# Sample attention with key positions on partitions, key pages laid out by the host, and suffix sums by TensorE

## The chip, the core and the metric

The kernel runs on one core of a Trainium2 chip. Its engines are TensorE (PE, with its weight loads shown as PEld), VectorE (DVE), ScalarE (ACT), GpSimd (POOL) and SyncE (SP), which works as a DMA queue here; 16 DMA engines move data between HBM and SBUF. The metric is device time in microseconds, the median of the runs.

## The reference

One inference step of a two-layer decoder trunk for a prompt of 256 tokens and eight sequences ("samples") of eight new tokens each. All is float32. What matters here is one part of layer 0: stick-breaking attention of the eight samples, each over 1024 past positions in eight pages of 128 and its own eight new positions, 12 heads of 64. Cut to it:

```
z = einsum('bqhd,bkhd->bhqk', q, k) * scale + bias      # k: 1024 paged + 8 new
valid = k_pos < q_pos
log_keep = where(valid, log_sigmoid(-z), 0)
after = cumsum(log_keep, reverse=True) - log_keep       # sum over later positions
wts = where(valid, exp(log_sigmoid(z) + after), 0)
out = einsum('bhqk,bkhd->bqhd', wts, v)
```

With softplus(z) = max(z, 0) + log(1 + exp(-|z|)), the weight is exp(z minus the sum of softplus(z) over this and all later positions), which is how both kernels compute it. The pages come through `page_table`, from `cache_sb_k` and `cache_sb_v`.

## The kernel before

The program is a row of stages with barriers between them: setup, the ada modulation, the input projection of layer 0 (`ab_in`), the pool mixer, attention of the prompt (`attp`), attention of the samples (`stage_attend_sample`, tiles named `atts_`), the output projection (`ab_out`), a PEER expert mixer, then layer 1 (input projection, convolution, `scan`, `state`, `gate`, output projection) and a second PEER mixer. A matmul written in the program names the stationary operand first (it is loaded as weights) and the moving one second. In float32 a written matmul shows in the trace as two entries and two weight loads; a transpose shows as one.

`stage_attend_sample` works through the eight sequences one by one, with the 96 pairs of head and query as rows (R = 96, on partitions) and positions along the free dimension.

- Pool (L900) gathers eight key pages `kp` and eight value pages `vp` per sequence, one indirect DMA for a page of 128 rows of 3,072 bytes. There is one buffer of each. The order is keys 0, keys 1, values 0, then keys b, values b−1 (L908 to L914). A key gather waits until the pages of the sequence before have been transposed, a value gather until the value matmuls of the sequence before are done.
- TensorE's `front(b)` transposes each page in two halves of three 128x128 pieces (L922, L926), which ACT (L984) and DVE (L1035) copy to `kT`. Then it makes the logits: 12 matmuls of 512 columns, with the queries `qb` (128x96) stationary (L934), and six of 8 columns for the new positions (L938).
- ACT adds the bias (L990, L993), DVE the mask of the new positions (L1039), ACT does Abs, Exp, Ln (L997 to L1001), DVE the softplus (L1044), a reversed scan over the 1,032 positions (L1046) and the subtraction (L1048), and ACT the last exponential (L1005).
- TensorE's `back(b)` transposes the weights (L948, L950), ACT copies them to `wT`, and TensorE multiplies them with the values: weights stationary (128x96), 384 columns of values moving, 16 matmuls and two for the new positions (L959, L960). Every head gets the product of all heads' values, so DVE masks it (L1055) and six matmuls fold it (L964) into `y_ab` (L1057).
- The order on TensorE is `front(0)`, then `front(b)`, `back(b-1)` in a hardware loop, then `back(7)`.

Two stages that the change leaves alone show shapes like the new ones. In `state`, L1502 has 128x128 weights and moves 8 columns, 16 written matmuls in a row (32 entries); L1511 has 64x128 weights and moves 128; L1497 are transposes. In `scan`, L1289 and L1302 come in groups of four written matmuls (eight entries), at 128x128 for the prompt and 64x64 for the samples.

Of the kernel before, what the change touches and what calls it, by code (L numbers as in the profile page):

```python
# [128 lines left out]
def apart(eng, sem):  # L129


    eng.wait_ge(sem, 1)
# [7 lines left out]
def stage_setup(nc, m, a):  # L140

    with Stage(nc, "setup") as s:
# [3 lines left out]
        hsel = s.sb("hsel", [96, HB, SQ])  # L146
# [11 lines left out]
        hz = s.sem("hsel_ready")  # L158
        with nc.Block() as block:
# [18 lines left out]
            def _(pool):  # L178
# [12 lines left out]
                for dst, src in ((m.upto_s, m.upto), (m.after_s, m.after), (m.seq_s, m.ones)):  # L191
# [11 lines left out]
                hm = m.headmask[:].rearrange("p (h d) -> p h d", d=HD)  # L203
                link(pool.memset(m.headmask[:], 1.0))
                link(pool.affine_select(out=hm, in_=hm, compare_op=ALU.is_ge, fill=0.0,
                                        base=0, pattern=[[-SQ, HB], [0, HD]], channel_multiplier=1))
                link(pool.affine_select(out=hm, in_=hm, compare_op=ALU.is_ge, fill=0.0,
                                        base=SQ - 1, pattern=[[SQ, HB], [0, HD]], channel_multiplier=-1))

                link(pool.memset(hsel[:], 1.0))  # L210
                link(pool.affine_select(out=hsel[:], in_=hsel[:], compare_op=ALU.is_gt, fill=0.0,
                                        base=0, pattern=[[-SQ, HB], [-1, SQ]], channel_multiplier=1))
                link(pool.affine_select(out=hsel[:], in_=hsel[:], compare_op=ALU.is_ge, fill=0.0,
                                        base=SQ - 1, pattern=[[SQ, HB], [0, SQ]], channel_multiplier=-1))
                pool.nop().then_inc(hz, 1)
# [23 lines left out]
            def _(dve):  # L239
# [3 lines left out]
                dve.tensor_reduce(m.qsel[:], m.ident[0:96, 0:96].rearrange("p (h q) -> p q h", q=SQ), AX.X, ALU.add).then_inc(vecd.sem, 1)  # L243
                dve.wait_ge(hz, 1)
                link = chained(dve, vecd)
                vecd.n = 2
                link(dve.tensor_reduce(m.far_s[:], hsel[:].rearrange("p h j -> p j h"), AX.X, ALU.add))
                link(dve.tensor_scalar(m.far_s[:], m.far_s[:], 1.0, -FAR, ALU.subtract, ALU.mult))
# [562 lines left out]

def stage_attend_sample(nc, m, a):


    R = HB * SQ
    pr = m.proj
    pos = pr[:].rearrange("p c t -> p (c t)")
    CH = D_B // P
    with Stage(nc, "atts") as s:
        pt_i = s.sb("pt_i", [P, NSEQ * PAGES], I32)  # L820
        pt_f = s.sb("pt_f", [P, NSEQ * PAGES])
        rows = s.sb("rows", [P, NSEQ * PAGES], U32)
        kcol = s.sb("kcol", [P, PAGES], U32)
        vcolx = s.sb("vcolx", [P, PAGES], U32)
        bias = s.sb("bias", [R, 1])
        kp = s.sb("kp", [P, PAGES, D_B])
        vp = s.sb("vp", [P, PAGES, D_B])
        kT = s.sb("kT", [P, CH, PAST])
        vnew = s.sb("vnew", [SQ, NSEQ, D_B])
        qb = s.sb("qb", [P, CH * 112])  # L830
        z = s.sb("z", [R, ZK])
        e = s.sb("e", [R, ZK])
        sp_ = s.sb("softplus", [R, ZK])
        su = s.sb("suffix", [R, ZK])
        zero = s.sb("zero", [R, ZK])
        wT = s.sb("wT", [P, PAGES * R])
        wTn = s.sb("wTn", [SQ, R])
        om = s.sb("om", [R, D_B])
        psk = [s.bank(f"psk{i}") for i in range(2)]
        psz = [s.bank(f"psz{i}") for i in range(2)]  # L840
        psm = s.bank("psm")
        psw = s.bank("psw")
        pso = [s.bank(f"pso{i}") for i in range(2)]
        loaded = s.sem("loaded")
        looked = Count(s.sem("rows_step"))
        kcoled = s.sem("kcol_ready")
        vcoled = s.sem("vcol_ready")
        kin, vin = m.paged[0:PAGES], m.paged[PAGES:2 * PAGES]
        kturn = s.sem("k_turned", opened=True)
        kkept = s.sem("k_kept_act", opened=True)  # L850
        kkept2 = s.sem("k_kept_dve", opened=True)
        qset = s.sem("q_set")
        cleared = s.sem("cleared")
        scored = s.sem("scored", opened=True)
        biased = s.sem("biased", opened=True)
        masked = s.sem("masked")
        actd = s.sem("act_step")
        logged = s.sem("logged")
        softp = s.sem("softplus_ready", opened=True)
        scanned = s.sem("scanned")  # L860
        expo = s.sem("exponent_ready")
        weighed = s.sem("weights_ready")
        wturn = s.sem("weights_turned", opened=True)
        wkept = s.sem("weights_kept", opened=True)
        mixed = s.sem("mixed", opened=True)
        kept = s.sem("outputs_masked", opened=True)
        folded = s.sem("outputs_turned", opened=True)
        done = s.sem("outputs_kept", opened=True)
        with nc.Block() as block:
            @block.sync  # L870
            def _(sp):
                sp.dma_start(pt_i[:], a["page_table"].rearrange("b g -> (b g)").unsqueeze(0).broadcast_to([P, NSEQ * PAGES])).then_inc(loaded, 16)
# [1269 lines left out]
```

## Time and profile before

| | |
|---|---|
| median of 3 runs | 3415.54 us (3414.5 to 3427.53) |
| the profiled execution | 3408.59 us, its span 3406.8 us |
| busy share of the span | PE 78%, PEld 41%, DVE 45%, ACT 20%, POOL 29% |
| granted TensorE clock, mean | 0.877 of 2.4 GHz |
| sample attention in the span | 412.85 to 767.1 us |

Starts in the rows are microseconds from the span's start. PE's busy time is that of its matmul entries, which overlap. The granted clock of a stretch is 1.0 at 2.4 GHz and 0.50 at 1.2 GHz. The entry behind an arrow names what ended the idle time before.

### The profile page before, as it was taken

Reading aid. Unit: us, or ns where it says so; the run is one execution under the profiler, and the core shown is the slowest. Engines: PE = TensorE matmul, PEld = TensorE weight load, DVE = VectorE, ACT = ScalarE, POOL = GpSimd, SP = SyncE. Lnnn points to the kernel's source line nnn. Section 1 sums busy time; section 2 is a strip of 40 time slices with the busy share of each in tenths; the row PEclk is TensorE's granted clock in tenths of the full one; section 3 lists DMA queues with packets and bytes.
Section 4 is the critical chain, followed back from the end, with each engine's and each line's share of the span. In section 5 each row is a group of like instructions: output and inputs, shape, how many; then the busy total and the mean of one; then the engine's idle time right before and its main releaser. Section 6 shows DMA issues by size and latency. Waiting matters only on the chain. (4 is left out here: it accounts for less than half of the span.)

```text
span 3406.8 us, 25784 instructions
## 1 busy us (share of the span) xinstructions
PE 2666.7 (78%) x8145; PEld 1410.6 (41%) x8145; DVE 1542.0 (45%) x3743; ACT 697.5 (20%) x1550; POOL 994.5 (29%) x859
## 2 busy tenths in 40 slices
PE   7877778887867778777788958986857777877776
PEld 2353244445622333333336747864543333333333
DVE  0112222221276667767631434133146666666663
ACT  1113333321211212222111122120121211211211
POOL 0000043320044444444420033200014444444441
PEclk9988889898989888989989968558979989888998
DMA  6435354423299999999963301423249999999994
GB/s 215 147 101 197 106 180 153 157 96 99 83 412 414 404 395 396 409 407 419 412 276 93 120 21 38 111 62 99 81 176 405 413 407 402 399 390 400 414 407 176
DMA packets 219164, 859.75 MB, mean 252 GB/s; under 512 B 16484, under 2 KB 98877, under 8 KB 137102
## 3 DMA queue, kind: packets, MB, share of 16 engines
q0 software_dynamic: 102400, 721.47, 53.1%
q1 hardware_dynamic: 116673, 137.21, 12.6%
q8 instruction: 39, 0.64, 0.1%
q14 instruction: 52, 0.43, 0.0%
HBM read 845.50 MB, written 13.18 MB: 252 GB/s over the span
## 5 line engine op out<-in xcount | busy, mean ns | idle before, releaser
L1849 POOL DMA_INDIRECT exp_uv<-in_peer_uv_dram,expert x640 | 771.7, 1206 | 1331.9 <-PE exp_acc L1880 819.4
L1879 PE MATMUL exp_acc<-exp_uv,exp_diag 128*128 128x512 f32 x1280 | 744.9, 666 | 404.2 <-ACT exp_diag L1896 403.7
L1930 DVE CUSTOM_DVE_ANT_0 exp_uv<-exp_uv,htok 128x1024 f32<-128x1024 f32 x640 | 772.0, 1226 | 500.1 <-DMA exp_uv<-in_peer_uv_dram,expert 491.5
L1880 PE MATMUL exp_acc<-exp_uv,exp_diag 128*128 128x512 f32 x1280 | 709.2, 638 | 0.0
L1879 PEld LDWEIGHTS exp_acc<-exp_uv,exp_diag 128*128 128x128 f32 x1280 | 253.7, 209 | 795.7 <-ACT exp_diag L1896 531.2
L1880 PEld LDWEIGHTS exp_acc<-exp_uv,exp_diag 128*128 128x128 f32 x1280 | 266.4, 208 | 351.8 <-issue 351.8
L1888 ACT ACTIVATE exp_act<-exp_dots 128x4 f32<-128x4 f32 x160 | 32.9, 205 | 1180.2 <-DVE exp_dots L1930 1180.2
L1896 ACT ACTIVATE exp_diag<-ident,exp_w 128x128 f32<-128x128 f32 x640 | 201.8, 386 | 0.0
L501 PE MATMUL ssd_in_ps<-hT,ssd_in_w 128*128 128x320 f32 x640 | 174.9, 437 | 10.4 <-ACT hT L398 10.4
L501 PE MATMUL peer_q_ps<-hT,peer_q_w 128*128 128x320 f32 x512 | 142.9, 443 | 20.8 <-ACT hT L398 20.8
L501 PEld LDWEIGHTS ssd_in_ps<-hT,ssd_in_w 128*128 128x128 f32 x640 | 122.9, 192 | 62.5 <-issue 12.7
L501 PEld LDWEIGHTS peer_q_ps<-hT,peer_q_w 128*128 128x128 f32 x512 | 99.7, 195 | 64.0 <-issue 25.0
L900 POOL DMA_INDIRECT atts_vp<-in_cache_sb_v_dram,atts_vcolx x64 | 62.4, 975 | 155.4 <-PE atts_pso L960 136.0
L959 PE MATMUL atts_pso<-atts_vp,atts_wT 128*96 128x384 f32 x256 | 94.6, 523 | 6.3 <-ACT atts_wT L1009 5.1
L501 PE MATMUL ab_in_ps<-hT,ab_in_w 128*128 128x320 f32 x320 | 88.4, 440 | 10.4 <-ACT hT L398 10.4
L288 PE MATMUL attp_psr<-attp_w,cT 128*9 128x512 f32 x192 | 88.9, 617 | 9.0 <-DMA attp_w<-in_ada_w_dram 5.0
L501 PE MATMUL ssd_out_ps<-y_ssd,ssd_out_w 128*128 128x320 f32 x256 | 70.6, 439 | 32.3 <-DMA ssd_out_w<-in_ssd_w_out_dram 32.3
L288 PE MATMUL ada_psr<-ada_w,cT 128*9 128x512 f32 x192 | 85.3, 603 | 11.8 <-DMA ada_w<-in_ada_w_dram 11.8
L934 PE MATMUL atts_psz<-atts_kT,atts_qb 128*96 128x512 f32 x192 | 87.7, 615 | 7.2 <-DVE atts_kT L1035 6.5
L501 PEld LDWEIGHTS ab_in_ps<-hT,ab_in_w 128*128 128x128 f32 x320 | 61.9, 194 | 36.9 <-issue 12.3
L900 POOL DMA_INDIRECT atts_kp<-in_cache_sb_k_dram,atts_kcol x64 | 60.9, 952 | 42.8 <-PE atts_psk L926 24.8
L501 PEld LDWEIGHTS ssd_out_ps<-y_ssd,ssd_out_w 128*128 128x128 f32 x256 | 49.4, 193 | 53.5 <-issue 33.8
(402 smaller groups left out, 2646.7 us busy)
## 6 DMA issues: line engine op xcount, KB each, us to landing
ada_w<-in_ada_w_dram SPq DMA_DIRECT2D x12, 2048.0 KB, 7.9
attp_w<-in_ada_w_dram SPq DMA_DIRECT2D x12, 2048.0 KB, 7.8
ssd_in_w<-in_ssd_w_in_dram SPq DMA_DIRECT2D x20, 1024.0 KB, 5.3
peer_q_w<-in_peer_wq_dram SPq DMA_DIRECT2D x16, 1024.0 KB, 5.4
ab_in_w<-in_ab_w_in_dram SPq DMA_DIRECT2D x10, 1024.0 KB, 5.1
exp_uv<-in_peer_uv_dram,expert POOLq DMA_INDIRECT x640, 9.2
out_ssm_sample_dram<-state_hd SPq DMA_DIRECT2D x8, 1024.0 KB, 5.2
ssd_out_w<-in_ssd_w_out_dram SPq DMA_DIRECT2D x4, 2048.0 KB, 8.3
```

The source lines that it names most:

```text
L288: ins = pe.matmul(bank[0:NCOND, :], self.m.cT[:, c, :], self.wt[k][:, c, :], start=(c == 0), stop=(c == KC - 1))
L501: ins = pe.matmul(ps[k][j][:, 0:T], wt[k][:, c, j * P:(j + 1) * P], src[:, c, :], start=(c == 0), stop=(c == kcn - 1))
L900: pool.indirect_dma_start(pages[:, j, :], None, table, bass.IndirectOffsetOnAxis(ap=col[:, j:j + 1], axis=0)).then_inc(land[j], 16)
L934: ins = pe.matmul(psz[half][0:R, :], qb[:, c * R:(c + 1) * R], kT[:, c, half * 512:(half + 1) * 512], start=(c == 0), stop=(c == CH - 1))
L959: pe.matmul(pso[half][0:R, 0:384], wT[:, j * R:(j + 1) * R], vp[:, j, cols], start=(j == 0), stop=False)
L1849: pool.indirect_dma_start(slot(g)[:], None, table, bass.IndirectOffsetOnAxis(ap=experts[:, g:g + 1], axis=0)).then_inc(landing(g)[0], 16)
L1879: pe.matmul(acc[t % 2][0][:], diag[g % (2 * GRP)][:], slot(g)[:, D:D + 512], start=False, stop=False, skip_group_check=True)
L1880: pe.matmul(acc[t % 2][1][:], diag[g % (2 * GRP)][:], slot(g)[:, D + 512:2 * D], start=False, stop=False, skip_group_check=True).then_inc( ...
L1888: act.activation(act4[:, i % 2, :], dots[:, i % 2, :], ACT.Gelu).then_inc(acted, 1)
L1896: act.mul(diag[g % (2 * GRP)][:], m.ident[:], w4[:, i % 2, k:k + 1]).then_inc(diagd, 1)
L1930: dve.tensor_tensor_reduce(slot(g)[:, 0:D], slot(g)[:, 0:D], m.htok[:, t, :], 1.0, 0.0, ALU.mult, ALU.add, dots[:, i % 2, k:k + 1]).then_i ...
```

## The change

The sample attention is turned over: positions lie on partitions, pairs of head and query along the free dimension.

- The host lays out the key cache anew (`cache_kT`): in each page the 128 channels of a chunk come first, then chunk and position. A key page arrives with channels on partitions, so it isn't transposed on the chip. The gathers keep their size, number and order on Pool.
- `score(b)`: for each page and each of six chunks (two heads) the piece of the page is stationary (128x128) and the 16 columns of the two heads' queries move. The new keys are taken from the projection of all eight sequences (64 columns stationary), with a mask for the positions of other sequences. The result is positions by 96 for nine blocks, in two PSUM banks.
- DVE makes the logits (scale, bias, mask), ACT does Abs, Exp, Ln over 864 columns of 128 partitions. DVE makes the softplus, and eight adds of 96 columns, each waiting for the one before, give for each block the sum over later blocks (`later`).
- `suffix(b)`: the sum over later positions in a block by a matmul with the triangular matrix `onward`, plus a matmul with ones over `later`: four matmuls of 480 or 384 columns.
- `mix(b)`: the pieces of the value pages are stationary (128x128) and 16 columns of weights move: 54 matmuls. The result has the form of `yT`; two DVE copies take it.
- z, the weights and the output bank have two buffers; keys and values still have one each. All loops are written out. The order on TensorE is score 0; then for each b: score b+1, suffix b, mix b−1; then mix 7.
- In setup, the masks `far_s`, `headmask` and `qsel` and the DVE steps that wait for them give way to `onward` and `far_t`.

The core of the diff (removed: the bodies of `front`, `back` and of the loops on ACT and DVE shown above):

```diff
+    def fetch_keys(self, pool, b):
+        table = self.a["cache_kT"].rearrange("g p c k -> (g p) (c k)")
+        for j in range(PAGES):
+            if b:
+                pool.wait_ge(self.kread, PAGES * (b - 1) + j + 1)
+            pool.indirect_dma_start(self.kp[:, j, :], None, table,
...
+    def fetch_values(self, pool, b):
+        table = self.a["cache_sb_v"].rearrange("n g p h d -> (n g p) (h d)")
+        if b:
+            pool.wait_ge(self.mixed, b)
+        for j in range(PAGES):
+            pool.indirect_dma_start(self.vp[:, j, :], None, table,
...
+    def score(self, pe, b):
+        W = 2 * SQ
+        if b == 0:
+            pe.wait_ge(self.opset, 4)
+        for j in range(PAGES):
+            pe.wait_ge(self.kin[j], 16 * (b + 1))
+            if b and j in (0, 5):
+                pe.wait_ge(self.zset, 3 * (b - 1) + (1 if j == 0 else 3))
+            half, jj = (0, j) if j < 5 else (1, j - 5)
+            for c in range(self.CH):
+                o = jj * self.COLS + c * W
+                ins = pe.matmul(self.psz[half][:, o:o + W], self.kp[:, j, c * P:(c + 1) * P], self.qb[:, b, c * W:(c + 1) * W], start=True, stop=True)
+            ins.then_inc(self.kread, 1)
+        for c in range(self.CH):
+            o = 3 * self.COLS + c * W
+            ins = pe.matmul(self.psz[1][0:TS, o:o + W], self.m.proj[:, 8 + c, TP:T], self.qb[:, b, c * W:(c + 1) * W], start=True, stop=True)
+        ins.then_inc(self.scored, 1)
+
+    def suffix(self, pe, b):
+        pe.wait_ge(self.tailed, 9 * b + 9)
+        for half, (lo, hi) in enumerate(self.cuts):
+            if b:
+                pe.wait_ge(self.expo, 2 * (b - 1) + half + 1)
+            pe.matmul(self.psu[half][:, 0:hi - lo], self.m.onward[:], self.sp_[:, lo:hi], start=True, stop=False)
+            pe.matmul(self.psu[half][:, 0:hi - lo], self.m.ones[:], self.later[:, lo:hi], start=False, stop=True).then_inc(self.summed, 1)
+
+    def mix(self, pe, b):
+        W = 2 * SQ
+        w, o = self.w[b % 2], self.pso[b % 2]
+        pe.wait_ge(self.weighed, b + 1)
+        if b >= 2:
+            pe.wait_ge(self.done, 2 * (b - 1))
+        for c in range(self.CH):
+            for j in range(PAGES):
+                if c == 0:
+                    pe.wait_ge(self.vin[j], 16 * (b + 1))
+                pe.matmul(o[:, c * W:(c + 1) * W], self.vp[:, j, c * P:(c + 1) * P], w[:, j * self.COLS + c * W:j * self.COLS + (c + 1) * W],
+                          start=(j == 0), stop=False)
+            ins = pe.matmul(o[:, c * W:(c + 1) * W], self.vnew[:, c * P:(c + 1) * P],
+                            w[0:TS, PAGES * self.COLS + c * W:PAGES * self.COLS + (c + 1) * W], start=False, stop=True)
+        ins.then_inc(self.mixed, 1)
...
+        for g in range(7, -1, -1):
+            dve.tensor_tensor(self.later[:, g * cols:(g + 1) * cols], self.later[:, (g + 1) * cols:(g + 2) * cols],
+                              self.sp_[:, (g + 1) * cols:(g + 2) * cols], ALU.add).then_inc(self.tailed, 1)
+            dve.wait_ge(self.tailed, 9 * b + 8 - g)
...
+                t.fetch_keys(pool, 0)
+                t.fetch_keys(pool, 1)
+                for b in range(NSEQ):
+                    t.fetch_values(pool, b)
+                    if b + 2 < NSEQ:
+                        t.fetch_keys(pool, b + 2)
...
+                t.score(pe, 0)
+                for b in range(NSEQ):
+                    if b + 1 < NSEQ:
+                        t.score(pe, b + 1)
+                    t.suffix(pe, b)
+                    if b:
+                        t.mix(pe, b - 1)
+                t.mix(pe, NSEQ - 1)
...
+    k = np.asarray(inputs["cache_sb_k"])
+    inputs["cache_kT"] = k.reshape(k.shape[1], PAGE, D_B // P, P).transpose(0, 3, 2, 1)
```

## Rows read from the trace of the kernel before

**Rows 1.** Busy time by stretch: PE, PEld, DVE, ACT, POOL, granted clock, DMA share, GB/s.
```profile
412.85:767.10 354.25, 295.36 (x1128) 154.12 (x1128) 89.40 (x138) 104.67 (x160) 127.24 (x147) 0.89 0.44 143
```

**Rows 2.** Timeline of setup: start, us, engine, line, operation, idle before and releaser.
```profile
9.16 7.35 PE L230 MATMUL setup_psx<-ident,setup_xrow 128*128 128x128 f32 x24 [9.16 <-DMA setup_vrow<-in_ssd_conv_w_dram]
...
9.65 0.17 DVE L248 TENSOR_SCALAR far_s<-far_s 96x8 f32<-96x8 f32 x1
```

**Rows 3.** Timeline of TensorE where one sequence of the sample attention ends.
```profile
537.13 0.88 PE L960 MATMUL atts_pso<-atts_vnew,atts_wTn 8*96 x2
...
538.65 1.41 PEld L964 LDWEIGHTS atts_pso<-qsel,atts_om 96*128 96x128 f32 x12 [1.29 <-DVE atts_om L1055]
538.65 1.51 PE L964 MATMUL atts_pso<-qsel,atts_om 96*128 96x8 f32 x12 [0.65 <-DVE atts_om L1055]
...
540.01 0.52 PE L922 MATMUL atts_psk<-ident,atts_kp 128*128 128x128 f32 x3
```

**Rows 4.** Instructions on one tile: duration ns min/median/max, first and last start.
```profile
L964 PE MATMUL atts_pso<-qsel,atts_om x96: 256/256/361, 497.4 to 766.5; 96*128 96x8 f32 x96
```

**Rows 5.** Waits, 497 to 745 us: us in total, times, longest.
```profile
POOL atts_vp L900 <- PE atts_pso L960: 136.0, 7, 26.1
```

**Rows 6.** Instructions on the tiles of the logits, DVE.
```profile
L1039 DVE TENSOR_TENSOR atts_z<-atts_z,far_s x8: 161/164/165, 449.9 to 729.8; 96x8 f32<-96x8 f32 x8
...
L1046 DVE TENSOR_TENSOR_SCAN atts_suffix<-atts_softplus,atts_zero x8: 2303/2304/2304, 455.9 to 735.8; 96x1032 f32<-96x1032 f32 x8
```

**Rows 7.** Timeline of TensorE in the state stage.
```profile
2130.49 6.99 PE L1502 MATMUL state_psO<-xbc,state_hT 128*128 x32 [0.88 <-ACT state_hT L1525]
...
2144.53 3.77 PE L1497 MATMUL state_psT<-ident,state_h 128*128 128x128 f32 x16
2149.15 4.19 PE L1502 MATMUL state_psO<-xbc,state_hT 128*128 x32 [0.85 <-ACT state_hT L1525]
2153.28 7.19 PE L1511 MATMUL state_psN<-state_bm,xes 64*128 x32
...
2218.53 5.21 PE L1502 MATMUL state_psO<-xbc,state_hT 128*128 x32 [0.89 <-ACT state_hT L1525]
```

**Rows 8.** Busy time by stretch in the state and the scan stage, columns as in Rows 1.
```profile
2130.00:2137.00 7.00, 6.51 (x31) 6.52 (x31) 0.00 (x0) 0.23 (x1) 3.82 (x2) 0.50 0.56 152
2137.00:2146.00 9.00, 9.00 (x42) 8.75 (x42) 3.04 (x5) 0.31 (x1) 0.00 (x0) 0.50 0.00 0
...
2080.00:2086.00 6.00, 5.82 (x72) 5.31 (x71) 3.65 (x9) 2.07 (x5) 2.72 (x5) 1.00 0.01 3
2086.00:2090.00 4.00, 4.00 (x44) 3.67 (x42) 2.39 (x6) 0.79 (x3) 1.53 (x3) 0.67 0.00 0
```

**Rows 9.** Timeline of TensorE in the scan stage, groups of four 64x64 matmuls.
```profile
2084.53 0.63 PE L1302 MATMUL scan_psY<-xdt,scan_dec 64*64 64x64 f32 x8
...
2088.65 1.06 PE L1302 MATMUL scan_psY<-xdt,scan_dec 64*64 64x64 f32 x8
```

**Rows 10.** Timeline of TensorE, the 12 score matmuls of two sequences.
```profile
438.12 10.51 PE L934 MATMUL atts_psz<-atts_kT,atts_qb 128*96 128x512 f32 x24 [0.69 <-ACT atts_kT L984]
...
551.31 12.23 PE L934 MATMUL atts_psz<-atts_kT,atts_qb 128*96 128x512 f32 x24 [0.96 <-DVE atts_kT L1035]
```

**Rows 11.** Timeline of Pool: a first key gather, a first and a last value gather.
```profile
509.97 0.97 POOL L900 DMA_INDIRECT atts_kp<-in_cache_sb_k_dram,atts_kcol  x1 [2.46 <-PE atts_psk L926]
...
538.82 0.97 POOL L900 DMA_INDIRECT atts_vp<-in_cache_sb_v_dram,atts_vcolx  x1 [18.93 <-PE atts_pso L960]
...
547.60 0.94 POOL L900 DMA_INDIRECT atts_vp<-in_cache_sb_v_dram,atts_vcolx  x1 [0.30 <-issue]
```

**Rows 12.** The first key page: its gather, its first use, and all key gathers' landing.
```profile
422.32 1.17 POOL L900 DMA_INDIRECT atts_kp<-in_cache_sb_k_dram,atts_kcol  x1 [0.94 <-issue]
...
426.56 0.87 PE L922 MATMUL atts_psk<-ident,atts_kp 128*128 128x128 f32 x3 [16.37 <-DMA atts_kp<-in_cache_sb_k_dram,atts_kcol]
...
DMA to landing us min/median/max: 3.5/4.4/4.7
```

More of the change, by code:

```diff
@@ L879, in _ @@
-                vc_ = a["cache_sb_v"].rearrange("n g p h d -> (n g p) (h d)")
-                link = chained(pool, looked)
-                pool.wait_ge(loaded, 48)
-                link(pool.tensor_copy(pt_f[:], pt_i[:]))
-                link(pool.tensor_scalar(pt_f[:], pt_f[:], float(PAGE), m.rowid[:, 0:1], ALU.mult, ALU.add))
-                link(pool.tensor_copy(rows[:], pt_f[:]))
-                def fetch(b, col, coled, land, table, pages, used, per):
-                    first = isinstance(b, int) and b == 0
-                    if not first:
-                        past = value_of(pool, (b - 1) * 16 + 16)
-                        apart(pool, loaded)
-                        for j in range(PAGES):
-                            pool.wait_ge(land[j], past)
-                    pool.tensor_copy(col[:], rows[:, ds(b * PAGES, PAGES)]).then_inc(coled, 1)
-                    after, past = value_of(pool, b + 1), value_of(pool, b * per + OPEN)
-                    apart(pool, loaded)
-                    pool.wait_ge(coled, after)
-                    pool.wait_ge(used, past)
-                    for j in range(PAGES):
-                        pool.indirect_dma_start(pages[:, j, :], None, table, bass.IndirectOffsetOnAxis(ap=col[:, j:j + 1], axis=0)).then_inc(land[j], 16)
@@ L1003, in weights @@
-                def weights(b):
-                    act.wait_ge(expo, b + 1)
-                    act.activation(z[:], z[:], ACT.Exp).then_inc(weighed, 1)
-                    act.wait_ge(mixed, OPEN + b * 2)
-                    for g in range(2):
-                        act.wait_ge(wturn, OPEN + b * 2 + 1 + g)
-                        act.copy(wT[:, 4 * g * R:4 * (g + 1) * R], psw[:, 0:4 * R]).then_inc(wkept, 1)
-                        if g == 0:
-                            act.copy(wTn[:], psw[0:SQ, 4 * R:5 * R]).then_inc(wkept, 1)
@@ L1013, in _ @@
-                keys(0)
-                with act.Fori(0, NSEQ - 1) as b:
-                    logits(b)
-                    keys(b + 1)
-                    weights(b)
-                logits(NSEQ - 1)
-                weights(NSEQ - 1)
+                t.soften(act, 0)
+                for b in range(NSEQ):
+                    if b + 1 < NSEQ:
+                        t.soften(act, b + 1)
+                    t.weigh(act, b)
             @block.vector
             def _(dve):
-                dve.memset(qb[:], 0.0).then_inc(cleared, 1)
@@ L1060, in _ @@
-                keys(0)
-                mask(0)
-                weights(0)
-                with dve.Fori(0, NSEQ - 1) as b:
-                    keys(b + 1)
-                    mask(b + 1)
-                    weights(b + 1)
-                    outputs(b)
-                outputs(NSEQ - 1)
+                t.operands(dve)
+                t.logits(dve, 0)
+                t.softplus(dve, 0)
+                for b in range(NSEQ):
+                    if b + 1 < NSEQ:
+                        t.logits(dve, b + 1)
+                    t.exponent(dve, b)
+                    if b + 1 < NSEQ:
+                        t.softplus(dve, b + 1)
+                    if b:
+                        t.outputs(dve, b - 1)
@@ L1072, in stage_conv @@
+                t.outputs(dve, NSEQ - 1)
 def stage_conv(nc, m, a):
```

331 lines of the change are left out of this document (133 added, 198 removed).

## The prediction

> **What bounds the kernel now.** I read the busy time by stretch first. The sample attention runs from 412.85 to 767.1 us, 354 us of the 3407, with TensorE busy for 295 of them, its granted clock at 0.89 and the DMA engines at 0.44 [rows 1]. Nothing outside this stage is touched but a few masks in setup, where every DVE copy of `xT` follows a TensorE transpose that itself waited for a DMA until 9.16 us, while the masks ended at 9.65 [rows 2]; I cost that edit at nothing (without that cover it would be a gain of some 2 us).
>
> Inside the stage the timeline gives the repeating pattern: the fold matmuls (L964) of one sequence start at 497.4 (first of that line's 96 entries) and of the next at 538.65, so a sequence costs 41.2 us [rows 3, 4]. In it TensorE transposes eight key pages, runs 12 score matmuls of 512 columns (each written matmul in float32 shows as two entries), transposes the weights and runs 18 matmuls of 384 columns. The waits say who is late: Pool waits for TensorE's value matmuls (136 us in 7 waits), and TensorE's own waits on others are small [rows 5]. So TensorE sets the pace, and only its own order of work and what it waits for matter.
>
> **What the change removes.** All of that 41.2 us: 48 transposes with their copies on ACT and DVE, the 512-column scores, the weight transposes, the 384-column products and the fold. ACT keeps three activations and an exponential of about its old length, and DVE trades a 2.30 us scan for eight short adds; L1039, an add on 8 columns, takes 0.16 us, so eight of 96 columns with a wait each are some 3 us [rows 6]. Both engines' chains (some 10 us) have a whole iteration to finish, because TensorE scores sequence b+1 before it needs sequence b's result. I cost them at nothing; the cover is a TensorE iteration of over 40 us.
>
> **What it adds on TensorE.** Per sequence 48 written matmuls that load a 128x128 piece of a key page and move only 16 columns, 6 more on the new keys (64 columns of weights), 4 of 480 or 384 columns for the suffix sums, and 54 that load values and move 16 columns. A 16-column matmul is all weight load, so its price is the load's. The rows give two prices. In the present stage, at 0.89 granted on average [rows 1], L964 (128 columns of weights, 8 moving) ran 12 loads in 1.41 us: 0.118 each, 0.235 per written matmul [rows 3]. The state stage's L1502 has exactly the new shape, 128x128 weights and 8 moving columns, 16 written matmuls at a time: 6.99 us at a granted 0.50, which is 0.437 each, and 4.19 us at best [rows 7, 8]. L1511 beside it moves 128 columns in 7.19 us, so going from 8 to 16 columns costs nothing that can be seen.
>
> **Which of the two prices?** The granted clock decides, and here I take the low one. In the state stage TensorE is busy for 9.00 of 9.00 us in L1511 and 6.51 of 7.00 in L1502 with 0.50 granted [rows 8]; the clock rises only after the transposes, and after every L1502 stretch of 4.19 to 5.21 us the following L1511 is again at its slow 7.19 [rows 7]. In the scan stage the same happens as soon as the 64x64 matmuls take over: eight of them take 0.63 us at 2084.5 and 1.06 at 2088.7, and the grant goes from 1.00 to 0.67 with TensorE busy all the time [rows 8, 9]. In both stages the engine had no gaps and fell from 2.4 to 1.2 GHz. The Trainium skill ("TensorE: Matmul & The Clock Gate", section "Why this matters for your kernels") says to keep TensorE busy without idle gaps to get its full clock. By that rule the new streams would run at 0.235; the rows just named disagree, so I let it be a rival and not the sum.
>
> The suffix matmuls move 1728 columns. L934 did 12 of 512 columns, 6144, in 10.51 us from a high clock and 12.23 from a low one [rows 3, 10]: 2.9 us for 1728, plus the 1.7 us that a low start costs, 4.6 (bounds 2.9 and 5.8, all at the low clock). They are the one dense wide stretch, so the clock should be high when they end, and what follows gains as L1502 did, 6.99 − 4.19 = 2.8 us.
>
> So, per sequence: scores 48 x 0.437 = 21.0, new keys 1.4 (half the weights), suffix 4.6, values 54 x 0.437 − 2.8 = 20.8. That is 47.8 us of TensorE for 41.2 before: already slower.
>
> **What it adds as a wait.** Pool issues the gathers in this order: keys 0, keys 1, values 0, keys 2, values 1, keys 3, and so on, the same as before. But TensorE now runs score(b+1), suffix(b), mix(b−1) in iteration b, one sequence deeper. values(b) waits until mix(b−1), the last step of iteration b, has read the one value buffer, and keys(b+2), which score(b+2) needs at the very start of iteration b+1, is queued behind it on Pool. Before, keys for the next sequence were issued while TensorE was still in the scores of this one: the eight key gathers that begin at 509.97 ran under scores and values, and TensorE found the pages there at 540.01 [rows 3, 11]. Now TensorE stands idle at the head of iterations 2 to 6. The price: the value gather follows the last value matmul by 0.8 us (538.01 to 538.82), eight issues come at a pace of 1.25 us (538.82 to 547.60 in seven steps), 10.0 in all, and a page is usable some 4.3 us after its issue starts (422.32 to 426.56; landing 4.4 in the middle, 4.7 at most, also where 16 gathers follow each other) [rows 3, 11, 12]. Sum 15.1 us. Pages then come every 1.25 us while a page of scores takes 2.6, so later pages are not waited for.
>
> **The walk.** The first key page lands at 426.0 (one Pool copy less than now). score 0 to 448.4; score 1 to 470.8 (its pages are refetched as score 0 frees them); suffix 0 to 475.4; score 2, whose first part has the high clock, 19.6, to 495.0; suffix 1 to 499.6; mix 0 to 520.4. Five iterations of 15.1 + 22.4 + 4.6 + 20.8 = 62.9 us reach 834.9. Then two unhidden value gathers: after mix 5, values 6 need 0.8 + 4.3 + 7 x 1.25 = 13.9 us for the last page, then 47 matmuls remain, 20.5: 34.4 us; after mix 6 the same for values 7. 903.7, and 0.8 for the last copies: 904.5 against 767.1 now. That is +137 us. The profiled execution took 3408.6 us (span 3406.8), so 3546; the median of the runs is 6.9 us above the profiled one, so I predict 3552. With every matmul at the low clock (suffix 5.8, no 2.8 back) an iteration is 66.9 and the total +166: 3582. With longer stretches of high clock after each suffix, some 3 us less an iteration: 3525.
>
> **Rivals.**
> - *The clock stays high* (other side: not slower). Then scores are 12.0, suffix 2.9, values 12.7: 27.6 us of work plus the same 15.1 of waiting is 42.7 an iteration against 41.2, with cheaper ends; the walk ends at about 749, −18 us, and some 10 less gain if each wait makes a low start. 3397 to 3407. It decides as soon as the 16-column streams hold the grant at 1.0. For: L1502 stretches ran at 4.19 to 5.21 after transposes. Against: none lasted. (The rule of the Trainium skill's page named above would give this case.) Chance 0.11.
> - *Half high*: the streams recover in part, as each 16-column move is twice L1502's 8. Some 9 us less in each of eight sequences than the forecast: 3480. Chance 0.10.
> - *The keys aren't late* because Pool's order doesn't bind (the change's overlap works as its own order on TensorE suggests), clock low: 5 x 15.1 less, 3476. The code speaks against it, since the wait stands ahead of the key gathers on one queue. Chance 0.04.
> - *Both* full clock and keys in time: Pool's 16 gathers then bound a sequence at 20 us and TensorE at 28; about 100 us faster, 3315. Chance 0.03.
> - *Forecast*: low clock and late keys. Chance 0.72, its own range 3525 to 3585.
>
> Unrolled loops (some 3,600 matmul entries' worth of straight code on TensorE) I cost at nothing: the scan stage keeps its pace with many short groups and no idle [rows 9]. Nor do I expect the next stage to move: its start waits for its own weights after this stage's end in either kernel.
>
> **Numbers.** The range 3480 to 3590 holds the forecast and the half-high case. A difference under 0.5% (17 us) is about what a measurement of this kernel can't tell from none. Faster by more than that: 0.04 (the last rival, and a bit of the first). Within: 0.10. Slower: 0.86.
>
> **What would show it.** Right: idle TensorE of some 15 us with a key gather as its releaser, five times; entries of the score and value lines about 0.218 us apart at a granted clock near 0.5; the suffix lines starting slow and ending fast; a period near 63; a tail of two 34 us mixes after the last score. Wrong: a granted clock over 0.8 in the stage (then 3400), or key gathers issued during the value matmuls (then 75 us less).

## The result, and the profile after

The changed kernel took 3543.15 us in the median of four runs (3530.26 to 3548.85), the kernel before 3417.92 (3414.5 to 3427.53) beside it: a ratio of 1.0363, with a 95% interval of 1.0334 to 1.0391. The change made the kernel slower by some 125 us.

The busy time by stretch, columns as in [rows 1]: core time, PE, PEld, DVE, ACT, POOL, granted clock, DMA share, GB/s. The first row is the sample attention, the second a piece of its loop, the third all that follows.

```profile
412.00:900.00 488.00, 389.62 (x1783) 361.99 (x1783) 50.33 (x136) 50.06 (x48) 123.27 (x131) 0.53 0.32 104
530.00:660.00 130.00, 96.84 (x455) 90.25 (x455) 11.87 (x32) 12.52 (x12) 34.16 (x37) 0.54 0.33 110
900.00:3547.00 2647.00, 2049.94 (x5987) 1118.36 (x5986) 1377.35 (x3431) 492.12 (x1237) 840.93 (x686) 0.87 0.71 281
```

The stage that took 354 us at a grant of 0.89 [rows 1] now takes 490, at 0.53. TensorE has 33 us of idle time in 130 of the loop. The stage's own end is a finer measure than the total. I take it from the first load of `ab_out_w`, which SP issues when the last copies of the stage are done: 768.00 before, 903.67 after. The stage alone lost 135.7 us. Behind that point lie 3547.0 − 903.67 = 2643.3 us, against 3406.8 − 768.0 = 2638.8 before; the profiles of all kernels below have 2635 to 2659 there, with no order that follows their edits, so I read nothing into those 5 us.

The timeline of TensorE, one iteration (start, us, engine, line, operation, idle before and its releaser):

```profile
533.87 20.66 PE L886 MATMUL atts_psz<-atts_qb,atts_kp 128*128 128x16 f32 x96 [14.85 <-DMA atts_kp<-in_cache_kT_dram,atts_rows]
554.46 1.46 PE L890 MATMUL atts_psz<-atts_qb,proj_ab 128*64 128x16 f32 x12
555.85 1.97 PE L899 MATMUL atts_psu<-atts_softplus,onward 128*128 128x480 f32 x2
557.61 1.81 PE L900 MATMUL atts_psu<-atts_later,ones 128*128 128x480 f32 x2
559.21 1.49 PE L899 MATMUL atts_psu<-atts_softplus,onward 128*128 128x384 f32 x2
560.49 1.49 PE L900 MATMUL atts_psu<-atts_later,ones 128*128 128x384 f32 x2
561.77 1.91 PE L913 MATMUL atts_pso<-atts_wT,atts_vp 128*128 128x16 f32 x16
...
563.94 2.38 PE L913 MATMUL atts_pso<-atts_wT,atts_vp 128*128 128x16 f32 x16
...
566.78 3.59 PE L913 MATMUL atts_pso<-atts_wT,atts_vp 128*128 128x16 f32 x16
...
597.67 7.65 PE L886 MATMUL atts_psz<-atts_qb,atts_kp 128*128 128x16 f32 x35 [14.58 <-DMA atts_kp<-in_cache_kT_dram,atts_rows]
```

From 533.87 to 597.67 is 63.8 us, against 41.2 [rows 3, 4]. A written score matmul takes 20.66 / 48 = 0.430 us, the low price. The value matmuls (L913) behind the suffix sums start at the high one, 1.91 us for 16 entries, and are at 3.59 from the third group on: the clock that the wide suffix matmuls brought back is lost within some 5 us of narrow ones, with no idle time between. The waits of the stage (us in total, times, longest) name both late parties, and Pool's timeline shows how they hang together:

```profile
POOL atts_vp L871 <- PE atts_pso L915: 292.5, 7, 52.2
...
PE atts_psz L886 <- DMA atts_kp<-in_cache_kT_dram,atts_rows: 86.2, 6, 14.8
```

```profile
519.29 0.94 POOL L871 DMA_INDIRECT atts_vp<-in_cache_sb_v_dram,atts_rows  x1 [52.25 <-PE atts_pso L915]
...
528.04 0.95 POOL L871 DMA_INDIRECT atts_vp<-in_cache_sb_v_dram,atts_rows  x1 [0.30 <-issue]
529.29 0.95 POOL L863 DMA_INDIRECT atts_kp<-in_cache_kT_dram,atts_rows  x1 [0.30 <-issue]
```

Pool stood 52.25 us at a value gather, waiting for the previous sequence's last value matmul; the eight issues come at 1.25 us, and only then, at 529.29, the first key gather, whose page TensorE uses at 533.87. The 86.2 us are 12.7 at the stage's start and five waits of 14.5 to 14.85.

### The profile page after: what moved, and what is told of

It reads as the page before. It is cut to its first block and busy times, and to the rows that moved or that the text cites. A ratio compares the mean times of both kernels' runs of the same rounds, so it can differ in the third digit from the quotient of the medians.

```text
span 3547.0 us, 26334 instructions
## 1 busy us (share of the span) xinstructions
PE 2767.2 (78%) x8809; PEld 1624.4 (46%) x8809; DVE 1502.8 (42%) x3738; ACT 643.0 (18%) x1438; POOL 969.7 (27%) x841
## 5 line engine op out<-in xcount | busy, mean ns | idle before, releaser
L1828 POOL DMA_INDIRECT exp_uv<-in_peer_uv_dram,expert x640 | 753.8, 1178 | 1362.9 <-PE exp_acc L1859 843.8
L886 PE MATMUL atts_psz<-atts_qb,atts_kp 128*128 128x16 f32 x768 | 162.0, 370 | 86.2 <-DMA atts_kp<-in_cache_kT_dram,atts_rows 86.2
L886 PEld LDWEIGHTS atts_psz<-atts_qb,atts_kp 128*128 128x128 f32 x768 | 161.5, 327 | 87.5 <-DMA atts_kp<-in_cache_kT_dram,atts_rows 74.0
L913 PE MATMUL atts_pso<-atts_wT,atts_vp 128*128 128x16 f32 x768 | 155.1, 348 | 13.7 <-DMA atts_vp<-in_cache_sb_v_dram,atts_rows 13.7
L913 PEld LDWEIGHTS atts_pso<-atts_wT,atts_vp 128*128 128x128 f32 x768 | 150.3, 296 | 19.3 <-DMA atts_vp<-in_cache_sb_v_dram,atts_rows 11.0
L871 POOL DMA_INDIRECT atts_vp<-in_cache_sb_v_dram,atts_rows x64 | 61.2, 956 | 310.1 <-PE atts_pso L915 292.5
```

What stands on the lines that cost most here:

```text
L871: pool.indirect_dma_start(self.vp[:, j, :], None, table, bass.IndirectOffsetOnAxis(ap=self.rows[:, b * PAGES + j:b * PAGES + j + 1], axis= ...
L886: ins = pe.matmul(self.psz[half][:, o:o + W], self.kp[:, j, c * P:(c + 1) * P], self.qb[:, b, c * W:(c + 1) * W], start=True, stop=True)
L913: pe.matmul(o[:, c * W:(c + 1) * W], self.vp[:, j, c * P:(c + 1) * P], w[:, j * self.COLS + c * W:j * self.COLS + (c + 1) * W], start=(j = ...
L1828: pool.indirect_dma_start(slot(g)[:], None, table, bass.IndirectOffsetOnAxis(ap=experts[:, g:g + 1], axis=0)).then_inc(landing(g)[0], 16)
```

## The experiments

My theory is that two things add up: matmuls that move 16 columns per 128x128 load hold the clock at its low level, and the keys are late because their gathers stand behind a waiting one. The rivals are that the clock is low because TensorE idles in those waits, that the number of loads and not the columns is what counts, and that the DMA engines themselves are late. A last question is whether the host's key layout, which the change brings along, is itself a gain or a loss. None of the kernels leaves anything out; the widened ones compute more columns than they use.

They were timed in three groups, each beside runs of the kernel before: its median is 3426.28 us (3404.69 to 3439.72) for keys first, wide scores, wide values and the host's keys, 3415.59 (3406.83 to 3420.48) for the other three of the table, and 3413.54 (3403.19 to 3426.39) for two narrower kernels that come further down.

| kernel | median us | ratio to before, interval | stage's end | grant, 530 to 600 us |
|---|---|---|---|---|
| before | (above) | 1 | 768.00 | 0.93 |
| the change | 3543.15 | 1.0363 [1.0334, 1.0391] | 903.67 | 0.52 |
| keys first | 3469.35 | 1.0143 [1.0086, 1.0199] | 826.80 | 0.57 |
| two value buffers | 3460.54 | 1.0152 [1.0127, 1.0178] | 810.54 | 0.57 |
| wide scores | 3472.93 | 1.0136 [1.0081, 1.0192] | 822.51 | 0.62 |
| wide values | 3511.61 | 1.0248 [1.0193, 1.0303] | 863.36 | 0.62 |
| all wide, keys first | 3348.49 | 0.9805 [0.9777, 0.9833] | 701.46 | 1.00 |
| and two value buffers | 3308.24 | 0.9697 [0.9679, 0.9714] | 659.98 | 1.00 |
| before, with the host's keys | 3344.35 | 0.9757 [0.9701, 0.9812] | 706.09 | 0.92 |

The last column is taken from the same stretch of the span in each, whatever step a kernel is at in it.

**Keys first.** Pool's order alone:

```
                     if b + 2 < NSEQ:
                         t.fetch_keys(pool, b + 2)
+                    t.fetch_values(pool, b)
...
-                    t.fetch_values(pool, b)   # stood ahead of the keys
```

> The changed kernel with one swap on Pool: keys b+2 are gathered before values b. My theory has two separate causes, late keys (15.1 us of idle TensorE in five iterations, 14.9 measured) and the low clock of the 16-column streams. It expects the five waits of about 14.7 us to go, hence -73 us, 3543 to about 3470, the period from 63 to about 48, and the granted clock of the stage still between 0.5 and 0.6, since the narrow streams make it low and not the idle time. Rival A (the idle time before each score stretch is what makes the clock low): with no idle time the grant rises towards 1.0, a written 16-column matmul costs 0.24 instead of 0.43, and the time falls by 150 us or more. Rival B (the gathers are limited by the DMA engines, not by their order): the waits stay and the time moves by less than 20 us.

Measured: 3469.35, and the stage ends 76.9 us earlier. The only wait for keys left is the one at the start; in the loop TensorE never stands still. In the two last value stretches it still waits for value pages, 14.3 us in all. The scores, and the stretch in columns as above:

```profile
610.87 20.66 PE L886 MATMUL atts_psz<-atts_qb,atts_kp 128*128 128x16 f32 x96
```
```profile
530.00:660.00 130.00, 130.00 (x607) 120.56 (x606) 16.71 (x45) 18.77 (x18) 34.62 (x37) 0.55 0.36 118
```

Busy for 130.00 of 130.00 us, and the grant is 0.55. The waits cost 77 us and were the queue's order; they aren't what keeps the clock down, and the DMA engines had room.

**Two value buffers**, the order left as it was: `vp` and its semaphores doubled, so values(b) wait for mix(b−2).

```
-        if b:
-            pool.wait_ge(self.mixed, b)
+        if b >= 2:
+            pool.wait_ge(self.mixed, b - 1)
```

> The changed kernel with a second value buffer (and its own semaphores), Pool's order left as it is: values of sequence b now wait for the mix of b-2 instead of b-1. Theory (late keys come only from the value wait that stands ahead of them on Pool): the five waits of some 15 us at the head of the iterations go although the order of the queue is unchanged, and the values of the last two mixes are there in time, which takes up to another 14 us each from the two tails. 75 + 2 x 14 = 103 us less than the change: about 3440, period near 49, each 16-column matmul still at about 0.43 us. Rival (the order of the queue itself, or the DMA engines, make the keys late): waits of over 8 us stay at the head of the iterations, and the time is above 3500.

Measured: 3460.54, the stage's end 93.1 us earlier than the change's. The five waits are gone here too, although the gathers of the values still stand ahead of those of the keys: what made the keys late is the wait, and the order passed it on. I had expected 103. The five waits hold (5 x 14.7 = 74 us); the tails gave 19 and not 28, since a mix with all its pages there still takes 22 to 24 us, nearly all of it at the low clock (3.59 us for 16 entries), where in the change the last mix, which waits for its pages, ends 34.8 us behind the one before it.

**Wide scores.** Each score matmul moves 96 columns instead of 16: `qb` gets zeros around the 16 columns of a chunk, and the six chunks of a page accumulate in the same 96 columns. The number of loads and matmuls is the same.

```
-                o = jj * self.COLS + c * W
-                ins = pe.matmul(self.psz[half][:, o:o + W], self.kp[:, j, c * P:(c + 1) * P], self.qb[:, b, c * W:(c + 1) * W], start=True, stop=True)
+                o = jj * self.COLS
+                ins = pe.matmul(self.psz[half][:, o:o + self.COLS], self.kp[:, j, c * P:(c + 1) * P], self.qb[:, b, c * self.COLS:(c + 1) * self.COLS],
+                                start=(c == 0), stop=(c == self.CH - 1))
```

> The changed kernel, Pool's order as it is, with each score matmul moving 96 columns instead of 16: the six chunks of a page accumulate into the page's 96 columns, and the moving operand is zero outside the chunk's own 16. The number of matmuls and weight loads is the same and six times as many columns move. My theory (the low clock comes from how few columns move for each load): the score stretch lifts the clock after a slow start, most of its matmuls cost 0.24 instead of 0.43, the stretch falls from 22.1 to about 14 us, the suffix matmuls run fast (2.9 instead of 5), and the total falls by some 80 us to about 3463. Rival (a small matmul costs its load and a fixed overhead, whatever the clock does, or the idle gap keeps the clock low): no gain, or a loss of up to 10 us, since nothing is saved and more columns move.

Measured: 3472.93, the stage's end 81.2 us earlier, with the waits for keys still there.

```profile
606.90 12.98 PE L886 MATMUL atts_psz<-atts_qb,atts_kp 128*128 128x96 f32 x96 [14.76 <-DMA atts_kp<-in_cache_kT_dram,atts_rows]
...
620.94 1.07 PE L901 MATMUL atts_psu<-atts_softplus,onward 128*128 128x480 f32 x2
```

Six times the columns take 12.98 us where 20.66 stood (12.98 to 14.20 in the five iterations), after the same wait of 14.8 us. TensorE starts low after it and gets its clock back on the way; the suffix sums behind it are at full speed from their first entry (1.07 instead of 1.97). So neither the number of loads nor the idle time is the cause: it is the form of the matmul. Three things changed in that form, though: the columns, the accumulation, and that 80 of the 96 moved columns are zeros. The next run has neither of the other two.

**Wide values.** The value matmuls move all 96 columns of weights (of which 16 are kept) and accumulate over the pages just as before, in two banks for each sequence.

```
-                pe.matmul(o[:, c * W:(c + 1) * W], self.vp[:, j, c * P:(c + 1) * P], w[:, j * self.COLS + c * W:j * self.COLS + (c + 1) * W],
+                pe.matmul(to, self.vp[:, j, c * P:(c + 1) * P], w[:, j * N:(j + 1) * N],
```

> The changed kernel with each value matmul moving all 96 columns of weights instead of the chunk's 16, into two banks per sequence; the columns not wanted are left unread. Loads and matmuls are as many as before. My theory: the clock, lifted by the suffix matmuls, stays up through the value stretch, which costs about 13 us instead of 20.9, and the two last stretches about 8 us less each: 8 x 8 = -64 us, about 3479. Key waits stay at 14.7 us. Rival (fixed overhead of small matmuls): no change, 3543.

Measured: 3511.61, a gain of 31.5 us, half of what I expected; the stage's end is 40.3 us earlier. A group of 16 entries inside the loop and one of the last mix, and the busy time of that mix in the loop:

```profile
609.30 2.02 PE L915 MATMUL atts_pso<-atts_wT,atts_vp 128*128 128x96 f32 x16
...
839.96 3.73 PE L915 MATMUL atts_pso<-atts_wT,atts_vp 128*128 128x96 f32 x16
```
```profile
607.00:621.00 14.00, 14.00 (x109) 12.82 (x107) 3.58 (x10) 2.78 (x3) 0.00 (x0) 1.00 0.00 1
```

In the loop a mix keeps the high clock to its end (a grant of 1.00, 14 us for the whole against 21.3), with the same loads and the same accumulation; only a second bank and two small copies a sequence came with the columns. So it is the columns, with no padding of zeros among them, that keep a high clock. Whether they also bring back a low one this run does not show: the two last mixes, which begin while their pages land one by one, run low almost throughout. That is where the missing part went: the six mixes of the loop gained some 7.3 us each, and the two last together lost some 3. Why it stays low there was a new question.

**All wide, keys first.** The three edits together.

> The changed kernel with the three edits at once: key gathers ahead of value gathers on Pool, 96 moved columns in the score and in the value matmuls. Theory (16-column streams hold the clock down; wide ones let it rise): scores 13 us, suffix 3.7, mix 14, so a period near 31 us and the stage's end near 690 (eight periods from 423 and one paced last mix of 25): some 210 us less than the change, about 3330, granted clock of the stage over 0.8. Rival (the single gains only add: -74, -71 and -32): about 3366. Rival (without the waits of 15 us the wide streams too stay at the low clock): scores 22, suffix 6, mix 25, a period of 53, about 3500.

Measured: 3348.49, faster than the kernel before (0.9805), and halfway between the theory and the rival by which the gains only add. The stage says more: the single gains are 76.9 + 81.2 + 40.3 = 198.4 us, together they gave 202.2, so they add. In the loop the theory was even too careful, a period of 29.0 us with scores of 10.96; the two tails took it back, at 3.73 us for 16 entries. The rival by which wide streams too stay low (3500) is out. The two score stretches, the end of the pages' arrival in mix 6, and the busy time right behind it:

```profile
539.61 10.96 PE L886 MATMUL atts_psz<-atts_qb,atts_kp 128*128 128x96 f32 x96
...
568.59 10.96 PE L886 MATMUL atts_psz<-atts_qb,atts_kp 128*128 128x96 f32 x96
...
640.21 0.74 PE L917 MATMUL atts_pso<-atts_wT,atts_vp 128*128 128x96 f32 x2 [0.35 <-DMA atts_vp<-in_cache_sb_v_dram,atts_rows]
641.55 3.73 PE L917 MATMUL atts_pso<-atts_wT,atts_vp 128*128 128x96 f32 x16
```
```profile
640.00:662.00 22.00, 21.79 (x91) 20.08 (x91) 0.00 (x0) 0.00 (x0) 0.00 (x0) 0.50 0.00 0
```

**And two value buffers.** The same, with the second buffer, which takes the late pages away from the tails.

> The run before (key gathers first, 96 moved columns) with a second value buffer. Theory (a mix falls to the low clock where its value pages land one by one while it runs): no mix waits for pages, the two last mixes take 14 us like those of the loop instead of 25 to 30, and the time is 15 to 30 us under the run before it: about 3305. Rival (the last mixes are slow for another reason): same time as the run before it, last mixes of 25 us with all values landed.

Measured: 3308.24 us, 0.9697 [0.9679, 0.9714] of the kernel before, and the fastest of all. The stage's end is 41.5 us earlier than without the buffer, more than the 15 to 30 that I had expected, since with the slow clock the waits for pages go too. The busy time of the whole stage, and a group of the last mix:

```profile
423.00:658.00 235.00, 234.88 (x1791) 213.25 (x1792) 49.96 (x140) 50.07 (x48) 120.34 (x125) 0.99 0.64 213
```
```profile
644.14 2.02 PE L917 MATMUL atts_pso<-atts_wT,atts_vp 128*128 128x96 f32 x16
```

The last mix has 2.02 us in its groups like all others. So a wide mix keeps the clock that it finds: high behind the suffix sums, low where its pages trickle in. This says what the tails lost, some 20 us each, but not why a value stream that is dense for 20 us doesn't lift the grant from 0.50, where the score stream of the same width does so each time. The first score stretch of this kernel, right behind a wait of 12 us, shows the lift:

```profile
423.20:430.00 6.80, 6.80 (x33) 6.80 (x33) 0.00 (x0) 0.00 (x0) 5.28 (x6) 0.50 0.89 293
430.00:437.20 7.20, 7.20 (x66) 7.14 (x64) 0.66 (x1) 0.00 (x0) 5.37 (x7) 1.00 0.96 321
```

The two streams differ in their data as well: the score stream's moving operand is zeros in 80 of 96 columns, the value stream's has no padding. No run separates the two (scores with full columns, or values padded with zeros, would), so for the way back up the zeros are an untested rival to the width, and the cause stays open.

**How wide?** The fastest kernel again, with its scores on the key pages at 48 and at 16 moved columns.

```
+                H = self.COLS // 2
+                o = jj * self.COLS + c // 3 * H
+                q = c * self.COLS + c // 3 * H
+                ins = pe.matmul(self.psz[half][:, o:o + H], self.kp[:, j, c * P:(c + 1) * P], self.qb[:, b, q:q + H],
+                                start=(c % 3 == 0), stop=(c % 3 == 2))
```

> The fastest kernel so far (keys first, two value buffers, values at 96 moved columns), but each score matmul on a key page moves 48 columns instead of 96. Weight loads and their number are the same. Theory (any wider stream keeps the full clock, and a load hides the columns): score stretch 10.9 us as before, same time as the run with 96, about 3308. Rival (the clock goes with the columns moved, and 48 are too few): score stretches of 14 to 20 us at a granted clock under 0.8, 3335 to 3380.

> The same kernel with the score matmuls back at 16 moved columns, the values at 96. Theory (the 16-column stream itself lets the clock fall, also where TensorE comes from the full clock and never waits): scores 18 to 20.7 us, suffix 4 to 6 because it starts low, mix 14: a period near 41 against 29, about 3308 + 8 x 12 = 3404. Rival (the clock falls only where waits or other narrow streams had pulled it down before): scores 11.3 us, 3315.

Measured (and below the table, a score stretch of 48 columns with what follows it, its busy time, and that of the two first score stretches, which follow the wait at the stage's start):

| moved columns of a score matmul | score stretches in the loop | grant, 530 to 600 us | stage's end | median us, ratio |
|---|---|---|---|---|
| 96 | 10.96 us | 1.00 | 659.98 | 3308.24, 0.9697 |
| 48 | 15.74 to 17.07 us | 0.77 | 722.64 | 3368.15, 0.9856 [0.9824, 0.9888] |
| 16 | 16.24 to 18.90 us | 0.74 | 737.20 | 3390.5, 0.9920 [0.9892, 0.9948] |

```profile
543.27 17.07 PE L888 MATMUL atts_psz<-atts_qb,atts_kp 128*128 128x48 f32 x96
...
562.38 1.97 PE L903 MATMUL atts_psu<-atts_softplus,onward 128*128 128x480 f32 x2
```
```profile
543.30:560.30 17.00, 17.00 (x98) 16.91 (x97) 1.38 (x5) 0.00 (x0) 6.61 (x7) 0.62 0.50 148
421.60:465.00 43.40, 43.40 (x205) 42.99 (x205) 5.05 (x13) 4.05 (x4) 19.02 (x20) 0.50 0.59 192
```

For 16 columns the theory's order of size came (3390 for 3404): the narrow stream lets the clock fall also where it starts high and nothing ever waits. In a stretch of 18.9 us its grant averages 0.55. For 48 I had expected no loss at all, and the rival was right (3335 to 3380): the grant averages 0.62 over the 17 us, and the suffix sums found it low. The two first stretches of 48 columns, which start low, stay low through 43 us without a gap; they cost 20.7 us each, as with 16 columns. The narrower matmul took the longer stretch, although it is less work. With the number of columns the number of all-zero ones changes too (80 of 96, 32 of 48, none of 16), so these two runs don't part the one from the other; that the columns count without zeros rests on the run with wide values.

**The kernel before, with the host's keys.** The other direction: keep the old stage, and take from the change only the key pages laid out by the host, so that the transposes of the keys and their copies go.

```
-                kc_ = a["cache_sb_k"].rearrange("n g p h d -> (n g p) (h d)")
+                kc_ = a["cache_kT"].rearrange("g p c k -> (g p) (c k)")
...
-                        ins = pe.transpose(psk[0][:, c * P:(c + 1) * P], kp[:, j, c * P:(c + 1) * P], m.ident[:])
...
-                        ins = pe.matmul(psz[half][0:R, :], qb[:, c * R:(c + 1) * R], kT[:, c, half * 512:(half + 1) * 512],
-                                        start=(c == 0), stop=(c == CH - 1))
+                        ins = pe.matmul(psz[half][0:R, :].rearrange("p (g k) -> p g k", k=P), qb[:, c * R:(c + 1) * R],
+                                        kp[:, 4 * half:4 * half + 4, c * P:(c + 1) * P], start=(c == 0), stop=(c == CH - 1))
```

> One part of the change alone on the kernel before: the key pages come laid out by the host, so the 48 transposes and 16 copies per sequence go; the queries stay stationary with 512 columns of keys moving, and scan, weight transposes, value products and fold stay as they were. My theory says that this part is the gain and the narrow shapes are the loss: a period of 41.2 - 11.4 (transposes, 540.0 to 551.3) = 30 us, -90 us against the kernel before, 3418 to about 3328, granted clock 0.9 or more. Rival (the keys become late here too, since Pool can only refetch the pages once all 12 score matmuls have read them): the gain is half of that or less, 3375 or more.

Measured: 3344.35 us, 82 less than the kernel before beside it, near the 90 that the theory gave. The stage's own end is only 61.9 us earlier, two thirds of the 90; the other 20 us of the 82 lie outside the stage, where the profiles scatter by as much (2635 to 2659). The key layout that the change brings is a gain by itself by either measure; what the change does with it turned the sign. It is also most of what the fastest kernel gained: that one is 107 us below its own runs of before.

```profile
487.25 11.91 PE L924 MATMUL atts_psz<-atts_kp,atts_qb 128*96 128x512 f32 x24 [1.56 <-DVE atts_qb L1013]
...
518.57 13.31 PE L924 MATMUL atts_psz<-atts_kp,atts_qb 128*96 128x512 f32 x24 [1.55 <-DVE atts_qb L1013]
```

The period is 31.3 to 35.9 us. The scores take 11.9 to 13.6 us and not 10.51, which they take from a high clock [rows 10]; they begin low behind the fold (in the second one shown, a grant of 0.50 from 518.60 to 524.00 and 0.97 from there to 528.00), and that is a part of the gain that went.

## Why the prediction was right

It said 3552 us, with 3480 to 3590; the median is 3543.15. By its steps:

- *The bound.* TensorE sets the pace before and after: in the keys-first run it is busy for 130.00 of 130.00 us, and in the change its idle time is the wait for keys that the sum has as a term. Right.
- *What is removed costs nothing elsewhere.* Right: DVE is busy for 50.33 of 488 us, and TensorE has no wait of weight on either ACT or DVE. But the eight adds (L976) take 258 ns each, 16.5 us for all 64, or 2.1 a sequence without waits. I had said some 3.
- *The price of a narrow matmul.* 0.437 predicted for the 48 scores, 0.430 measured. L1502, the row of another stage with the same shape [rows 7, 8], carried this, and the rival with a full clock, to which I gave 0.11, did not come. The Trainium skill ("TensorE: Matmul & The Clock Gate", section "Why this matters for your kernels") asks for TensorE to be kept busy without idle gaps. The keys-first run has no gap in 130 us and a grant of 0.55: the rule isn't enough for streams of this form. (The state stage, from which the prediction argued, did have short gaps: 0.85 to 0.89 us before each L1502 stretch, 6.51 of 7.00 us busy [rows 7, 8].)
- *Suffix sums and what they give back.* 4.6 predicted. In the iteration shown it is 5.9 (555.85 to 561.77), all four lines at the low price and the clock back only as they end, but that is the longest of the five: they take 4.4 to 5.9 us, 5.1 in the mean. The value matmuls got (3.59 − 1.91) + (3.59 − 2.38) = 2.9 us back there, and 2.1 to 4.6 over the five, for the 2.8 assumed. The net cost is 1.9 us in the mean, for 1.8. The last of the five, where the clock is back halfway:

```profile
811.34 0.81 PE L899 MATMUL atts_psu<-atts_softplus,onward 128*128 128x384 f32 x2
811.99 0.81 PE L900 MATMUL atts_psu<-atts_later,ones 128*128 128x384 f32 x2
```

- *The late keys.* 15.1 predicted, 14.5 to 14.85 measured, five times; and by the keys-first run they are worth 76.9 us, for 5 x 15.1 = 75.5. Here the mechanism was also shown, since either of two edits that touch nothing else takes it away.
- *The walk.* First page used at 423.2 (426.0 predicted), a period of (786.27 − 533.87) / 4 = 63.1 (62.9), the five iterations over at 832.4 (834.9), the two tails 69.9 us together (68.8), the last value matmul's end at 902.4 (903.7).
- *The next stage.* TensorE starts it 5.2 us after the load of `ab_out_w` is issued (903.67 to 908.89), and 5.3 before (768.00 to 773.32). Nothing moved. In setup the first copy to `xT` came at 10.81 after and at 10.22 before: the edit there brought no gain, as assumed.
- *From the profile to the median.* The walk gave 3546 for a profiled run that took 3548.85. I then added 6.9 us, since the profiled run of before was below its median; after, the profiled run was the slowest of four and the median 5.7 below it. Which side of the median a profiled run falls on is chance, and that step made most of the 9 us of error.
- *Slips that carried nothing.* By its own terms the rival with the full clock ends at 745 and not at 749. And the "3,600 matmul entries" of straight code are 1,792 entries, with as many weight loads.

What the prediction did not see is how near the fast kernel was. It treated the narrow stream's price as a property of the shape that must be paid, and asked only which of two prices it is. It had both ends in hand: 0.235 at the full clock, and rows in which dense wide streams bring that clock back. The step not taken was to ask what more columns in the same loads would cost: the fastest kernel needs 235 us from its first score to its last value matmul (423 to 658), the change 479.

## What to carry to other kernels

Price small matmuls at the clock that the stream itself will be granted, and look for it in a stage of the same trace with the same shape, not in the stage to be changed. Where a stream loads 128x128 weights for a few moved columns, try moving more columns in the same loads, even useless ones: 96 instead of 16 took scores from 20.66 to 10.96 us here (with zeros in the columns added), and value groups of 16 entries from 3.59 to 2.02 (without zeros). And when the order of steps on one engine gets a sequence deeper, follow every queue that waits for the last step, and see what stands behind that wait; gathers that stood behind another's wait cost 77 us, and either a swap of two lines or a second buffer gave them back.

## What the runs showed of the hardware that was not expected

- TensorE, busy all the time and with the same loads in the same number, was granted 1.00 in score stretches with 96 moved columns, 0.62 in the longest of the loop with 48, and 0.55 in the longest with 16.
- All of the difference is the clock: within a level, an entry costs the same whether it moves 16 or 96 columns. From start to start that is 0.213 us at the low grant and 0.11 at the high one (there 16 entries take 1.96 us with 16 columns and 2.02 with 96, 2 entries 0.40 and 0.46). For 16 columns the change has 16 value entries in 3.59 us and 2 in 0.61, so 14 more take 2.98; for 96, all wide with keys first has 16 in 3.73 and 2 in 0.74, so 14 more take 2.99. Scores of 96 columns cost no less: in the fastest kernel's first stretch, still low, 11 entries from 425.76 on take 2.55 us and 16 take 3.62, so 5 more take 1.07.

```profile
843.23 0.61 PE L913 MATMUL atts_pso<-atts_wT,atts_vp 128*128 128x16 f32 x2 [2.01 <-DMA atts_vp<-in_cache_sb_v_dram,atts_rows]
```
```profile
425.76 2.55 PE L886 MATMUL atts_psz<-atts_qb,atts_kp 128*128 128x96 f32 x11
425.76 3.62 PE L886 MATMUL atts_psz<-atts_qb,atts_kp 128*128 128x96 f32 x16
```

- A dense stream doesn't always bring a low clock back. Scores of 96 columns, mostly zeros, did each time; scores of 48 columns did not in 43 us, nor did values of 96 columns in 22. I have no cause for it.
- The gathers kept their times under more load: 4.5 us to landing in the middle for keys in the change at 104 GB/s, and 4.4 in the fastest kernel at 213. Pool's pace of 1.25 us for an issue held as well where it did not wait for TensorE, so that 16 gathers, some 20 us, still fit under a period of 29.
